# Expert passes of 96 token slots instead of 128, in a two-layer hybrid trunk on one core

## The chip, the core and the metric

One core of one Trainium2 chip. The time is the device time of one execution in microseconds (us). Beside it stands one profiled execution, from which all rows are taken. Engines: PE is TensorE (PEld its weight loads), DVE is VectorE, ACT is ScalarE, POOL is GpSimd, SP is the engine that issues most transfers.

## The reference

Two layers over one sequence of 256 tokens of width 1024, float32. Layer 0 is dilated window attention beside a bidirectional RWKV-7 mixer, and a dense SwiGLU. Layer 1 is a short gated convolution beside a chunked DeltaNet, and then eight SwiGLU experts of inner width 3584, of which each token uses two:

```python
def moe_swiglu(h, router, w_gate, w_up, w_down):
    logits = (h @ router).astype(jnp.float32)
    probs = jax.nn.softmax(logits, axis=-1)
    top_p, top_i = lax.top_k(probs, TOP_K)                 # 2 of 8
    top_p = top_p / jnp.sum(top_p, axis=-1, keepdims=True)
    gates = jnp.einsum('bsk,bske->bse', top_p, one_hot(top_i, N_EXPERTS))
    out = jnp.zeros_like(h)
    for e in range(N_EXPERTS):
        out = out + gates[..., e:e + 1] * swiglu(h, w_gate[e], w_up[e], w_down[e])
    return out                       # swiglu: (silu(h @ w_gate) * (h @ w_up)) @ w_down
```

256 tokens with two experts each make 512 places, 64 for an expert on average. All other parts of the two layers stand ahead of this stage and are not touched.

## The kernel before

The experts run one after another, each on a block of up to 128 token slots. DVE's `select` (L1960 on) compares a row of slot numbers (`iot`) with each token's rank among its expert's tokens; the 0/1 matrix `sel` has a column per slot. For expert 0 `gather` (L2876 on) forms the token block by products with `sel`. For the others PE's `next_rows` gets the row numbers, POOL fetches these rows by an indirect transfer into `xtok`, and `turn_rows` (L2893 on) turns them with eight transposes. DVE weighs the block with the norm's gains (`weigh_tokens`, L1999), ACT rounds it (L1185) and DVE forms the remainder (L2008); `xgs` holds both parts.

**Products.** A float32 product is made of three products in a rounded type: high x high, high x low, low x high (`product`, L2872 to L2874). The tokens are the loaded side, 128 columns; 512 columns of weights stream. The result has a partition per token slot.

**The belt of weights.** An expert has 42 halves of 1 MB (7 chunks of the inner width; gate, up and down; two halves each), in the order gate j, up j, down j-1. SP fills a ring of seven halves, each as soon as DVE has finished with the half that was there. For each half ACT writes the rounded weights (L1219) into one of three stages `wst`, DVE the remainder (L2046), and PE runs twelve products on it. ACT may begin a half only when PE has done with the half three places before.

**Inside an expert.** After gate j and up j ACT applies silu (L1204) and DVE multiplies (L2030) into `ehr`, [slots, 512]. `turn` (L2928 on) turns it back with four transposes (L2931): the block is the loaded side, the identity streams. ACT rounds the turned block (L1207), DVE forms the remainder (L2034), and `down` uses both as its loaded side. ACT and DVE do all this on their one queue, between the splits of halves, at places written out by hand (`duties`): the copy of turn j-1 and silu j go ahead of the same split; the weighing of the next expert's tokens and their split go ahead of the last two.

**Around an expert.** ACT copies the result times the gate (L1171), and POOL adds it by row to a sum in HBM with an indirect transfer. The last expert's result is put in place by products with `selT`, split in two parts (L2908, L2909).

**Further pass.** If an expert has more than 128 tokens, a flag computed ahead of the experts makes every engine run all experts once more on the tokens of higher rank, after the output of the first pass has been stored.

Of the kernel before, what the change touches and what calls it, by code (L numbers as in the profile page):

```python
# [40 lines left out]
BLK = 16  # L41
LEV0 = 4
# [55 lines left out]
def hybrid_trunk(nc, A, out):  # L98
# [19 lines left out]
    with ctx:  # L118
# [399 lines left out]
        def _(sp):  # L518
# [96 lines left out]
        def _(pool):  # L615
            chain = [0]

            def link(ins):
# [88 lines left out]
            if UPTO >= 4:  # L707

                def move_rows(ps):

                    for a in range(TT + 1):
                        pool.dma_start(xsum[P * a:P * a + P, :], x_sb[:, a % TT, :]).then_inc(rows_added, 16)
                    for e in range(NE):
                        if e:
                            pool.wait_ge(ey_hi, 2 * (NE * ps + e))
                            pool.wait_ge(rows_added, 16 * (ADDED * ps + TT + 1 + e - 1))
                            pool.indirect_dma_start(xsum, bass.IndirectOffsetOnAxis(row_now[:, 0:1], 0), ysb, None,
                                                    compute_op=ADD).then_inc(rows_added, 16)
# [17 lines left out]
                with pool.If(pool.value_load(flag[0:1, 0:1], min_val=0, max_val=1) > 0):  # L736
                    pool.wait_ge(stored, 64)
                    move_rows(1)
                    pool.wait_ge(rows_moved, 16 * (MOVED + 2 * (NE - 1)))
# [4 lines left out]
        def _(act):  # L744
# [384 lines left out]
            if UPTO >= 4:  # L1129
# [35 lines left out]
                def result(ps, i, at):  # L1165
# [4 lines left out]
                    for n in range(2):  # L1170
                        act.activation(ysb[:, 512 * n:512 * n + 512], B[4 + n][:, :], ACT.Copy,  # L1171
                                       scale=gate_now[:, 0:1]).then_inc(ey_hi, 1)

                def last_result(ps):

                    act.wait_ge(rows_added, 16 * ADDED * (ps + 1))
                    for n in range(2):
                        act.wait_ge(half_ps, used_half(NE - 1, ps, PER - 2 + n))
                        act.activation(ysb_h[:, 512 * n:512 * n + 512], B[4 + n][:, :], ACT.Copy).then_inc(ey_hi, 1)

                def split_tokens(ps, i, nxt):

                    for r in range(2):
                        act.wait_ge(xg_sb, i * 2 + 2 * (nxt + NE * ps) + r + 1)
                        act.activation(xgs[:, 0, 4 * r:4 * r + 4, :], xg[:, 4 * r:4 * r + 4, :], ACT.Copy).then_inc(x_hi, 1)  # L1185

                def expert(ps, i, at, last_one=False):
# [3 lines left out]
                    def duty(what, j):  # L1191
# [6 lines left out]
                        elif what == "gates":  # L1198
                            if last_one:
                                act.wait_ge(st_ps, ps + 1)  # L1200
                                act.activation(selT, B[3][:, 0:TT * P], ACT.Copy).then_inc(st_sb, 1)
                        elif what == "silu":
                            act.wait_ge(half_ps, used_half(i, ps, at * PER + at_half["gate", j, 1]))
                            act.activation(esil[:, j % 2, :], B[j % 2][:, :], ACT.Silu).then_inc(eg_act, 1)  # L1204
# [27 lines left out]
                with act.If(act.value_load(flag[0:1, 0:1], min_val=0, max_val=1) > 0):  # L1232
                    all_experts(1)
# [3 lines left out]
        def _(dve):  # L1237
# [679 lines left out]
            if UPTO >= 4:  # L1917
# [49 lines left out]
                def low_result(ps, n):  # L1967
# [3 lines left out]
                    dve.tensor_tensor(ysb_l[:, c], B[4 + n][:, :], ysb_h[:, c].bitcast(F32), SUB).then_inc(ey_lo, 1)  # L1971
# [23 lines left out]
                def weigh_tokens(ps, i, nxt):  # L1995

                    for r in range(2):
                        dve.wait_ge(xg_ps, i * 2 + (2 * nxt + 2 * NE * ps + r + 1))
                        dve.tensor_tensor(xg[:, 4 * r:4 * r + 4, :], B[1 + 2 * r][:, :].rearrange("p (k s) -> p k s", k=4),  # L1999
                                          cols[:, fw + 4 * r:fw + 4 * r + 4].unsqueeze(2).to_broadcast([P, 4, P]),  # L2000
                                          MUL).then_inc(xg_sb, 1)

                def split_tokens(ps, i, nxt):

                    for r in range(2):
                        v = slice(4 * r, 4 * r + 4)
                        dve.wait_ge(x_hi, i * 2 + (2 * (nxt + NE * ps) + r + 1))
                        dve.tensor_tensor(xgs[:, 1, v, :], xg[:, v, :], xgs[:, 0, v, :].bitcast(F32), SUB).then_inc(x_lo, 1)  # L2008

                def expert(ps, i, at, last_one=False):  # L2010

                    def duty(what, j):
# [14 lines left out]
                        elif what == "product":  # L2027
                            dve.wait_ge(eg_act, i * NC_E + (NC_E * (at + NE * ps) + 1 + j))
                            dve.wait_ge(half_ps, used_half(i, ps, at * PER + at_half["up", j, 1]))
                            dve.tensor_tensor(ehr[:, j % 2, :], B[2 + j % 2][:, :], esil[:, j % 2, :],  # L2030
                                              MUL).then_inc(eh_rdy, 1)
                        elif what == "turned":
                            dve.wait_ge(ht_hi, i * NC_E + (NC_E * (at + NE * ps) + 1 + j))
                            dve.tensor_tensor(ehs[:, j % 2, 1], B[6 + j % 2][:, :].rearrange("p (k s) -> p k s", k=4),  # L2034
                                              ehs[:, j % 2, 0].bitcast(F32), SUB).then_inc(ht_lo, 1)
# [27 lines left out]
                dve.tensor_scalar(flag[:, :], cntf, float(P), None, ALU.is_gt).then_inc(flag_rdy, 1)  # L2063
                all_experts(0)
                link(dve.tensor_scalar(rank, rank, float(P), None, SUB))
                dve.wait_ge(flag_rdy, 1)
                with dve.If(dve.value_load(flag[0:1, 0:1], min_val=0, max_val=1) > 0):
                    dve.wait_ge(stored, 64)
                    dve.wait_ge(rows_moved, 16 * (MOVED + NE - 1))
                    select(slice(0, 1))  # L2070
                    all_experts(1)
# [3 lines left out]
        def _(pe):  # L2075
# [779 lines left out]
            if UPTO >= 4:  # L2855
# [20 lines left out]
                def gather(ps, i, at):  # L2876

                    pe.wait_ge(sel_rdy, i + (at + NE * ps + 1))
                    for k in range(KT):
                        for a in range(TT):  # L2880
                            last = pe.matmul(B[1 + 2 * (k // 4)][:, P * (k % 4):P * (k % 4) + P],
                                             xn[:, a, P * k:P * k + P], sel[:, a, :], start=(a == 0), stop=(a == TT - 1))
# [19 lines left out]
                def combine(ps, banks):  # L2902

                    for n in range(2):
                        pe.wait_ge(ey_lo, 2 * ps + n + 1)
                        for a in range(TT):
                            o, c = B[banks[2 * n + a]][:, :], slice(512 * n, 512 * n + 512)
                            pe.matmul(o, selT[:, P * a:P * a + P], ysb_h[:, c], start=True, stop=False)  # L2908
                            pe.matmul(o, selT[:, P * a:P * a + P], ysb_l[:, c],  # L2909
                                      start=False, stop=True).then_inc(cmb_ps, 1)  # L2910

                def expert(ps, i, at, last_one=False):

                    def project(kind, j):
                        o = B[j % 2 + (0 if kind == "gate" else 2)][:, :]
                        for h in range(2):
# [6 lines left out]
                            for k in range(4):  # L2923
                                last = product(o, xgs[:, 0, 4 * h + k, :], xgs[:, 1, 4 * h + k, :], r,
# [3 lines left out]
                    def turn(j):  # L2928
                        pe.wait_ge(eh_rdy, i * NC_E + (NC_E * (at + NE * ps) + 1 + j))
                        for k in range(EC // P):  # L2930
                            last = pe.transpose(B[6 + j % 2][:, P * k:P * k + P], ehr[:, j % 2, P * k:P * k + P],  # L2931
                                                ident[:, :])
                        last.then_inc(ht_ps, 1)

                    def down(j, halves=(0, 1)):
# [4 lines left out]
                        for h in halves:  # L2940
                            r = at_half["down", j, h]
                            pe.wait_ge(w_lo, i * PER + (PER * (at + NE * ps) + r + 1))
                            for n in range(2):
                                for k in range(2):
                                    last = product(B[4 + n][:, :], ehs[:, j % 2, 0, 2 * h + k, :],
                                                   ehs[:, j % 2, 1, 2 * h + k, :], r,
# [4 lines left out]
                    def down_halves(j):  # L2951
# [3 lines left out]
                        for n in range(2):  # L2955
                            for h in range(2):
                                for k in range(2):
                                    last = product(B[4 + n][:, :], ehs[:, j % 2, 0, 2 * h + k, :],
                                                   ehs[:, j % 2, 1, 2 * h + k, :], at_half["down", j, h],
# [43 lines left out]
                with pe.If(pe.value_load(flag[0:1, 0:1], min_val=0, max_val=1) > 0):  # L3003
                    all_experts(1)
# [40 lines left out]
```

## Time and profile before

| | |
|---|---|
| median of 3 runs | 1657.68 us (1657.66 to 1659.2) |
| the profiled execution | 1658.72 us, of which its span 1656.6 us |
| PE busy | 1627.0 us (98%), loads 1332.5 us |
| DVE busy | 1228.2 us (74%) |
| ACT busy | 983.9 us (59%) |
| POOL busy | 81.8 us (5%) |
| granted TensorE clock, mean | 0.994 of full speed |
| transfers | 440.39 MB, 266 GB/s over the span |

A matmul's end is modelled, and its time holds a fixed latency that overlaps its neighbours; what a stream of matmuls costs is read from the distance of their starts. A row `x4` merges four instructions, from the first start to the last end.

### The profile page before, as it was taken

How to read it: one execution, taken by the hardware profiler on the slowest of the kernel's cores; microseconds unless marked ns; L12 is line 12 of the kernel's file. 1: busy time of each engine (PE TensorE's matmuls, PEld its weight loads, DVE VectorE, ACT ScalarE, POOL GpSimd, SP SyncE). 2: the span in 40 equal slices, each digit the busy share in tenths (PEclk: the TensorE clock that was granted, in tenths of full speed). 3: DMA queues.
4: the chain of work that ended last, by engine and by line, in shares of the span. 5: the costliest groups of instructions: out<-in, count | busy, mean ns of one | idle time of the engine just before them, and what ended most of it. 6: DMA issues, size and time to landing. Idle time of an engine off the chain costs nothing.

```text
span 1656.6 us, 21902 instructions
## 1 busy us (share of the span) xinstructions
PE 1627.0 (98%) x8446; PEld 1332.5 (80%) x8446; DVE 1228.2 (74%) x1203; ACT 983.9 (59%) x955; POOL 81.8 (5%) x110
## 2 busy tenths in 40 slices
PE   8999999999999999999999999999999999999997
PEld 4868995999988875788788788888888888888886
DVE  6578655445423673888988988888888888988886
ACT  3356333433444432677777777777777777777774
POOL 2005120000000020000000000000000000000000
PEclk9999999999999999999999999999999999999999
DMA  6411014455443211899999999999999999999993
GB/s 249 111 63 38 1 52 152 155 201 188 147 168 132 102 51 54 350 422 397 358 382 380 363 388 363 373 378 363 385 368 363 390 379 356 387 369 349 412 377 116
DMA packets 102340, 440.39 MB, mean 266 GB/s; under 512 B 11114, under 2 KB 34942, under 8 KB 59262
## 3 DMA queue, kind: packets, MB, share of 16 engines
q1 hardware_dynamic: 99102, 427.90, 68.2%
q0 software_dynamic: 3168, 11.54, 2.3%
q8 instruction: 47, 0.77, 0.2%
q14 instruction: 23, 0.19, 0.0%
HBM read 431.54 MB, written 7.86 MB: 265 GB/s over the span
## 4 chain that ended last, share of the span: by engine, by line
PE 89%; DVE 6%; ACT 2%; issue 2%; DMA 0%; SPq 0%; DVEq 0%; ACTq 0%
PE bank L2872 16%; PE bank L2874 16%; PE bank L2873 16%; PE bank L2644 5%; PE bank L2574 4%; PE bank L2575 4%; PE bank L2573 4%; DVE split L2046 3%; PE bank L2154 3%; PE bank L2807 2%; PE bank L2118 2%; PE bank L2543 2%; ACT split L1219 2%; PE bank L2337 1%; PE bank L2931 1%
## 5 line engine op out<-in xcount | busy, mean ns | idle before, releaser
L2046 DVE TENSOR_TENSOR split<-ring,split 128x2048 fp32r<-128x2048 f32 x336 | 762.0, 2289 | 115.5 <-ACT split L1219 112.2
L1219 ACT ACTIVATE split<-ring 128x2048 fp32r<-128x2048 f32 x336 | 637.6, 1918 | 165.2 <-PE bank L2874 165.2
L2872 PE MATMUL bank<-split 128*128 128x512 f32 x896 | 354.3, 395 | 2.3 <-DVE split L2046 1.3
L2874 PE MATMUL bank<-split 128*128 128x512 f32 x896 | 349.4, 390 | 0.0
L2873 PE MATMUL bank<-split 128*128 128x512 f32 x896 | 348.6, 389 | 0.0
L2872 PEld LDWEIGHTS bank<-split 128*128 128x128 f32 x896 | 168.3, 188 | 38.9 <-DVE split L2046 4.2
L2874 PEld LDWEIGHTS bank<-split 128*128 128x128 f32 x896 | 168.2, 188 | 35.7
L2873 PEld LDWEIGHTS bank<-split 128*128 128x128 f32 x896 | 168.4, 188 | 33.0
L2872 PE MATMUL bank<-split,ehr_ 128*128 128x512 f32 x448 | 182.7, 408 | 4.3 <-DVE split L2046 4.3
L2874 PE MATMUL bank<-split,ehr_ 128*128 128x512 f32 x448 | 175.7, 392 | 0.0
L2873 PE MATMUL bank<-split,ehr_ 128*128 128x512 f32 x448 | 175.4, 391 | 0.0
L1690 DVE TENSOR_TENSOR ringr<-ring,split 128x2048 fp32r<-128x2048 f32 x33 | 75.3, 2292 | 85.9 <-ACT split L1001 85.9
L2574 PE MATMUL bank<-ringr,split 128*128 128x256 f32 (+1 forms) x440 | 134.1, 305 | 0.0
L2872 PEld LDWEIGHTS bank<-split,ehr_ 128*128 128x128 f32 x448 | 84.4, 188 | 34.8 <-DVE split L2046 11.4
L1001 ACT ACTIVATE split<-ring 128x2048 fp32r<-128x2048 f32 x33 | 62.7, 1915 | 81.8 <-DMA ring<-in_ev_ffn_up 46.4
L2573 PE MATMUL bank<-ehr_,split 128*128 128x256 f32 x352 | 99.8, 284 | 2.1 <-DVE ringr L1256 2.1
L2874 PEld LDWEIGHTS bank<-split,ehr_ 128*128 128x128 f32 x448 | 84.5, 189 | 18.8
L2575 PE MATMUL bank<-ehr_,ringr 128*128 128x256 f32 x352 | 99.0, 281 | 0.0
L2873 PEld LDWEIGHTS bank<-split,ehr_ 128*128 128x128 f32 x448 | 84.7, 189 | 15.7
L2644 PE MATMUL bank<-scr,ring 128*128 128x256 f32 x384 | 87.9, 383 | 0.3 <-issue 0.3
L2574 PEld LDWEIGHTS bank<-ringr,split 128*128 128x128 f32 x440 | 83.3, 189 | 3.8
L2644 PEld LDWEIGHTS bank<-scr,ring 128*128 128x128 f32 x384 | 71.3, 190 | 9.9 <-ACT scr L810 0.7
(529 smaller groups left out, 1872.5 us busy)
## 6 DMA issues: line engine op xcount, KB each, us to landing
ring<-in_od_moe_gate SPq DMA_DIRECT2D x112, 1024.0 KB, 7.3
ring<-in_od_moe_up SPq DMA_DIRECT2D x112, 1024.0 KB, 7.3
ring<-in_od_moe_down SPq DMA_DIRECT2D x112, 1024.0 KB, 7.2
ring<-in_od_w_in SPq DMA_DIRECT2D x7, 2048.0 KB, 7.7
ring<-in_ev_ffn_gate SPq DMA_DIRECT2D x11, 1024.0 KB, 5.4
ring<-in_ev_ffn_up SPq DMA_DIRECT2D x11, 1024.0 KB, 7.9
ring<-in_ev_w_in SPq DMA_DIRECT2D x5, 2048.0 KB, 9.0
ring<-in_ev_ffn_down SPq DMA_DIRECT2D x5, 2048.0 KB, 7.8
```

The source lines that it names most:

```text
L1001: act.activation(homes[q % NHOME], ring[:, v], ACT.Copy).then_inc(pc_hi, 1)
L1219: act.activation(wst[:, r % NSTAGE, 0, :], ring[:, (r % NHALF) * HALF:(r % NHALF + 1) * HALF], ACT.Copy).then_inc(w_hi, 1)
L1690: dve.tensor_tensor(ringr[:, v], ring[:, v], homes[q % NHOME].bitcast(F32), SUB).then_inc(pc_lo, 1)
L2046: dve.tensor_tensor(wst[:, r % NSTAGE, 1, :], ring[:, (r % NHALF) * HALF:(r % NHALF + 1) * HALF], wst[:, r % NSTAGE, 0, :].bitcast(F32), S ...
L2154: last = pe.matmul(B[6 + m % 2][:, SEQ * i:SEQ * i + SEQ], w8[:, k, P * f:P * f + P], hT[:, k, :], start=(k == 0), stop=(k == KT - 1))
L2573: pe.matmul(o, sh, mh, start=start, stop=False, skip_group_check=True)
L2574: pe.matmul(o, sh, ml, start=False, stop=False, skip_group_check=True)
L2575: return pe.matmul(o, sl, mh, start=False, stop=stop, skip_group_check=True)
L2644: last = pe.matmul(B[t % 2][:, SEQ * f:SEQ * f + SEQ], w8[:, k, c:c + P], hT[:, k, :], start=(k == 0), stop=(k == KT - 1))
L2872: pe.matmul(o, hi, wh, start=start, stop=False)
L2873: pe.matmul(o, hi, wl, start=False, stop=False)
L2874: return pe.matmul(o, lo, wh, start=False, stop=stop)
```

## The change

A pass has 96 slots (`CAP`), and the flag sends the kernel through two further passes instead of one when an expert has more than 96 tokens; three passes of 96 hold 256 tokens. Slot numbers from 96 on are set to a value that no rank takes, so `sel` keeps its 128 columns and its last 32 are empty. Products load 96 columns; turns, gathered rows and what follows them on ACT and DVE run over 96 of each 128 columns; indirect transfers move 96 rows. Results have 96 partitions.

```diff
+CAP = 96
+PASSES = -(-SEQ // CAP)
...
 SP
-                    sp.wait_ge(stored, 64)
-                    expert_pass(1)
-                    store(1)
-                    sp.wait_ge(stored, 128)
+                    for ps in range(1, PASSES):
+                        sp.wait_ge(stored, 64 * ps)
+                        expert_pass(ps)
+                        store(ps)
+                    sp.wait_ge(stored, 64 * PASSES)
...
 POOL
-            pool.iota(iot[:, :], pattern=[[1, P]], base=0, channel_multiplier=0,
+            pool.iota(iot[:, 0:CAP], pattern=[[1, CAP]], base=0, channel_multiplier=0,
                       allow_small_or_imprecise_dtypes=True)
+            pool.memset(iot[:, CAP:P], -2.0 * P * PASSES)
...
-  pool.indirect_dma_start(xsum, bass.IndirectOffsetOnAxis(row_now[:, 0:1], 0), ysb, None,
+  pool.indirect_dma_start(xsum, bass.IndirectOffsetOnAxis(row_now[0:CAP, 0:1], 0), ysb[0:CAP], None,
...
-  pool.indirect_dma_start(xtok, None, xrows, bass.IndirectOffsetOnAxis(row_next[:, 0:1], 0)
+  pool.indirect_dma_start(xtok[0:CAP], None, xrows, bass.IndirectOffsetOnAxis(row_next[0:CAP, 0:1], 0)
...
 ACT (result copies, silu, selT: partitions 0:CAP)
-  act.activation(xgs[:, 0, 4 * r:4 * r + 4, :], xg[:, 4 * r:4 * r + 4, :], ACT.Copy).then_inc(x_hi, 1)
+  act.activation(xgs[:, 0, 4 * r:4 * r + 4, 0:CAP], xg[:, 4 * r:4 * r + 4, 0:CAP], ACT.Copy).then_inc(x_hi, 1)
...
-  act.activation(ehs[:, j % 2, 0], B[6 + j % 2][:, :].rearrange("p (k s) -> p k s", k=4),
+  act.activation(ehs[:, j % 2, 0, :, 0:CAP],
+                 B[6 + j % 2][:, :].rearrange("p (k s) -> p k s", k=4)[:, :, 0:CAP],
                  ACT.Copy).then_inc(ht_hi, 1)
...
 DVE (product, low_result: partitions 0:CAP; weigh_tokens, split_tokens, turned: columns 0:CAP of each 128)
-  dve.tensor_tensor(xgs[:, 1, v, :], xg[:, v, :], xgs[:, 0, v, :].bitcast(F32), SUB).then_inc(x_lo, 1)
+  dve.tensor_tensor(xgs[:, 1, v, 0:CAP], xg[:, v, 0:CAP], xgs[:, 0, v, 0:CAP].bitcast(F32), SUB).then_inc(x_lo, 1)
...
-                dve.tensor_scalar(flag[:, :], cntf, float(P), None, ALU.is_gt).then_inc(flag_rdy, 1)
+                dve.tensor_scalar(flag[:, :], cntf, float(CAP), None, ALU.is_gt).then_inc(flag_rdy, 1)
                 all_experts(0)
-                link(dve.tensor_scalar(rank, rank, float(P), None, SUB))
                 dve.wait_ge(flag_rdy, 1)
...
+                    for ps in range(1, PASSES):
+                        link(dve.tensor_scalar(rank, rank, float(CAP), None, SUB))
...
 PE (gather: 96 columns of sel stream; combine: partitions 0:CAP)
-  last = pe.transpose(B[1 + 2 * (k // 4)][:, P * (k % 4):P * (k % 4) + P],
-                      xtok[:, P * k:P * k + P], ident[:, :])
+  last = pe.transpose(B[1 + 2 * (k // 4)][:, P * (k % 4):P * (k % 4) + CAP],
+                      xtok[0:CAP, P * k:P * k + P], ident[0:CAP, 0:CAP])
...
-  last = product(o, xgs[:, 0, 4 * h + k, :], xgs[:, 1, 4 * h + k, :], r,
+  last = product(o, xgs[:, 0, 4 * h + k, 0:CAP], xgs[:, 1, 4 * h + k, 0:CAP], r,
...
-  last = pe.transpose(B[6 + j % 2][:, P * k:P * k + P], ehr[:, j % 2, P * k:P * k + P],
-                      ident[:, :])
+  last = pe.transpose(B[6 + j % 2][:, P * k:P * k + CAP],
+                      ehr[0:CAP, j % 2, P * k:P * k + P], ident[0:CAP, 0:CAP])
...
-  last = product(B[4 + n][:, :], ehs[:, j % 2, 0, 2 * h + k, :], ehs[:, j % 2, 1, 2 * h + k, :], r,
+  last = product(B[4 + n][0:CAP, :], ehs[:, j % 2, 0, 2 * h + k, 0:CAP], ehs[:, j % 2, 1, 2 * h + k, 0:CAP], r,
```

## Rows read from the trace of the kernel before

**Rows 1.** The page: the chain that ended last, by engine.
```profile
PE 89%; DVE 6%; ACT 2%; issue 2%; DMA 0%; SPq 0%; DVEq 0%; ACTq 0%
```

**Rows 2.** Stretches: length; busy us and (count) by engine; granted clock; DMA share; GB/s.
```profile
668.00:676.00 8.00, 5.85 (x33) 5.29 (x33) 7.34 (x21) 3.72 (x3) 0.00 (x0) 0.79 1.03 412
1400.00:1500.00 100.00, 99.49 (x447) 80.92 (x446) 87.79 (x56) 73.11 (x49) 2.57 (x2) 1.00 0.98 373
```

**Rows 3.** Groups from 700 to 1640 us: busy us, mean ns | idle before, releaser.
```profile
L2046 DVE TENSOR_TENSOR split<-ring,split 128x2048 fp32r<-128x2048 f32 x328 | 744.0, 2289 | 112.5 <-ACT split L1219 109.2
L1219 ACT ACTIVATE split<-ring 128x2048 fp32r<-128x2048 f32 x327 | 620.7, 1918 | 162.1 <-PE bank L2874 162.1
...
L2034 DVE TENSOR_TENSOR ehr_<-bank,ehr_ 128x512 fp32r<-128x512 f32 x55 | 37.6, 684 | 0.0
```

**Rows 4.** PE in order of time, 913 to 927 us: start, us, instruction.
```profile
913.85 0.39 PE L2874 MATMUL bank<-split,ehr_ 128*128 128x512 f32 x1
...
914.47 0.40 PE L2873 MATMUL bank<-split,ehr_ 128*128 128x512 f32 x1
...
916.75 0.39 PE L2874 MATMUL bank<-split,ehr_ 128*128 128x512 f32 x1
...
917.80 0.39 PE L2873 MATMUL bank<-split,ehr_ 128*128 128x512 f32 x1
```

**Rows 5.** Groups of loads (partitions*columns, partitions x elements): busy us, mean ns | idle.
```profile
L2873 PEld LDWEIGHTS bank<-split 128*128 128x128 f32 x896 | 168.4, 188 | 33.0
...
L2356 PEld LDWEIGHTS bank<-arena 64*64 64x64 f32 x48 | 3.1, 134 | 0.6 <-ACT arena L944 0.4
...
L2682 PEld LDWEIGHTS bank<-xn,small 128*8 128x8 f32 x16 | 1.4, 90 | 2.1 <-issue 0.3
```

**Rows 6.** PE in order of time, 1640 to 1645 us.
```profile
1641.38 0.63 PE L2872 MATMUL bank<-split,ehr_ 128*128 128x512 f32 x1
...
1643.94 0.63 PE L2872 MATMUL bank<-split,ehr_ 128*128 128x512 f32 x1
```

**Rows 7.** PE in order of time, 1000 to 1030 us.
```profile
1005.28 0.60 PE L2931 MATMUL bank<-ident,arena 128*128 128x128 f32 x4
...
1005.94 0.39 PE L2873 MATMUL bank<-split 128*128 128x512 f32 x1
...
1028.10 1.03 PE L2897 MATMUL bank<-ident,arena 128*128 128x128 f32 x8
...
1029.21 0.39 PE L2873 MATMUL bank<-split,ehr_ 128*128 128x512 f32 x1
```

**Rows 8.** Groups of matmuls: two transposes (loaded partitions*columns, result).
```profile
L2110 PE MATMUL bank<-ident,vecrows 100*128 100x100 f32 x1 | 0.4, 429 | 0.0
...
L2111 PE MATMUL bank<-ident,vecrows 48*128 48x48 f32 x1 | 0.3, 339 | 0.0
```

**Rows 9.** PE in order of time, 959 to 962 us.
```profile
960.15 0.39 PE L2874 MATMUL bank<-split 128*128 128x512 f32 x1
...
960.71 0.39 PE L2873 MATMUL bank<-split,ehr_ 128*128 128x512 f32 x1
```

**Rows 10.** ACT and DVE in order of time, 954 to 961 us.
```profile
955.11 0.60 ACT L1207 ACTIVATE ehr_<-bank 128x512 fp32r<-128x512 f32 x1 [1.24 <-PE bank L2931]
...
958.03 4.50 DVE L2046 TENSOR_TENSOR split<-ring,split 128x2048 fp32r<-128x2048 f32 x2 [1.24 <-ACT split L1219]
```

**Rows 11.** DVE in order of time, 901 to 928 us.
```profile
909.92 1.28 DVE L1999 TENSOR_TENSOR arena<-bank,cols 128x512 f32<-128x512 f32 x2
...
913.32 0.69 DVE L2034 TENSOR_TENSOR ehr_<-bank,ehr_ 128x512 fp32r<-128x512 f32 x1
913.92 1.28 DVE L2008 TENSOR_TENSOR split<-arena,split 128x512 fp32r<-128x512 f32 x2
915.12 6.69 DVE L2046 TENSOR_TENSOR split<-ring,split 128x2048 fp32r<-128x2048 f32 x3
```

**Rows 12.** PE in order of time, 671 to 679 us.
```profile
671.70 5.44 PE L2881 MATMUL bank<-arena,xn 128*128 128x128 f32 x32 [0.70 <-DVE arena L1964]
```

More of the change, by code:

```diff
@@ L1170, in result @@
                     for n in range(2):
-                        act.activation(ysb[:, 512 * n:512 * n + 512], B[4 + n][:, :], ACT.Copy,
-                                       scale=gate_now[:, 0:1]).then_inc(ey_hi, 1)
+                        act.activation(ysb[0:CAP, 512 * n:512 * n + 512], B[4 + n][0:CAP, :], ACT.Copy,
+                                       scale=gate_now[0:CAP, 0:1]).then_inc(ey_hi, 1)
                 def last_result(ps):
@@ L1178, in last_result @@
                         act.wait_ge(half_ps, used_half(NE - 1, ps, PER - 2 + n))
-                        act.activation(ysb_h[:, 512 * n:512 * n + 512], B[4 + n][:, :], ACT.Copy).then_inc(ey_hi, 1)
+                        act.activation(ysb_h[0:CAP, 512 * n:512 * n + 512], B[4 + n][0:CAP, :], ACT.Copy).then_inc(ey_hi, 1)
                 def split_tokens(ps, i, nxt):
@@ L1200, in duty @@
                                 act.wait_ge(st_ps, ps + 1)
-                                act.activation(selT, B[3][:, 0:TT * P], ACT.Copy).then_inc(st_sb, 1)
+                                act.activation(selT[0:CAP], B[3][0:CAP, 0:TT * P], ACT.Copy).then_inc(st_sb, 1)
                         elif what == "silu":
                             act.wait_ge(half_ps, used_half(i, ps, at * PER + at_half["gate", j, 1]))
-                            act.activation(esil[:, j % 2, :], B[j % 2][:, :], ACT.Silu).then_inc(eg_act, 1)
+                            act.activation(esil[0:CAP, j % 2, :], B[j % 2][0:CAP, :], ACT.Silu).then_inc(eg_act, 1)
                         elif what == "turned":
                             act.wait_ge(ht_ps, i * NC_E + (NC_E * (at + NE * ps) + 1 + j))
-                            act.activation(ehs[:, j % 2, 0], B[6 + j % 2][:, :].rearrange("p (k s) -> p k s", k=4),
+                            act.activation(ehs[:, j % 2, 0, :, 0:CAP],
+                                           B[6 + j % 2][:, :].rearrange("p (k s) -> p k s", k=4)[:, :, 0:CAP],
                                            ACT.Copy).then_inc(ht_hi, 1)
@@ L1232, in _ @@
                 with act.If(act.value_load(flag[0:1, 0:1], min_val=0, max_val=1) > 0):
-                    all_experts(1)
+                    for ps in range(1, PASSES):
+                        all_experts(ps)
         @block.vector
@@ L2062, in _ @@
                 link(dve.tensor_reduce(cntf, B[4][:, 16:24], AX.X, MAX))
-                dve.tensor_scalar(flag[:, :], cntf, float(P), None, ALU.is_gt).then_inc(flag_rdy, 1)
+                dve.tensor_scalar(flag[:, :], cntf, float(CAP), None, ALU.is_gt).then_inc(flag_rdy, 1)
                 all_experts(0)
-                link(dve.tensor_scalar(rank, rank, float(P), None, SUB))
                 dve.wait_ge(flag_rdy, 1)
                 with dve.If(dve.value_load(flag[0:1, 0:1], min_val=0, max_val=1) > 0):
[L2068 to L2071, printed above, removed]
+                    for ps in range(1, PASSES):
+                        link(dve.tensor_scalar(rank, rank, float(CAP), None, SUB))
+                        dve.wait_ge(stored, 64 * ps)
+                        dve.wait_ge(rows_moved, 16 * (MOVED + ps * (NE - 1)))
+                        select(slice(0, 1))
+                        all_experts(ps)
         @block.tensor
@@ L2880, in gather @@
                         for a in range(TT):
-                            last = pe.matmul(B[1 + 2 * (k // 4)][:, P * (k % 4):P * (k % 4) + P],
-                                             xn[:, a, P * k:P * k + P], sel[:, a, :], start=(a == 0), stop=(a == TT - 1))
+                            last = pe.matmul(B[1 + 2 * (k // 4)][:, P * (k % 4):P * (k % 4) + CAP],
+                                             xn[:, a, P * k:P * k + P], sel[:, a, 0:CAP], start=(a == 0), stop=(a == TT - 1))
                         if k % 4 == 3:
@@ L2907, in combine @@
                             o, c = B[banks[2 * n + a]][:, :], slice(512 * n, 512 * n + 512)
-                            pe.matmul(o, selT[:, P * a:P * a + P], ysb_h[:, c], start=True, stop=False)
-                            pe.matmul(o, selT[:, P * a:P * a + P], ysb_l[:, c],
+                            pe.matmul(o, selT[0:CAP, P * a:P * a + P], ysb_h[0:CAP, c], start=True, stop=False)
+                            pe.matmul(o, selT[0:CAP, P * a:P * a + P], ysb_l[0:CAP, c],
                                       start=False, stop=True).then_inc(cmb_ps, 1)
@@ L2914, in project @@
                     def project(kind, j):
-                        o = B[j % 2 + (0 if kind == "gate" else 2)][:, :]
+                        o = B[j % 2 + (0 if kind == "gate" else 2)][0:CAP, :]
                         for h in range(2):
@@ L2944, in down @@
                                 for k in range(2):
-                                    last = product(B[4 + n][:, :], ehs[:, j % 2, 0, 2 * h + k, :],
-                                                   ehs[:, j % 2, 1, 2 * h + k, :], r,
+                                    last = product(B[4 + n][0:CAP, :], ehs[:, j % 2, 0, 2 * h + k, 0:CAP],
+                                                   ehs[:, j % 2, 1, 2 * h + k, 0:CAP], r,
                                                    slice(D * k + 512 * n, D * k + 512 * n + 512),
@@ L2957, in down_halves @@
                                 for k in range(2):
-                                    last = product(B[4 + n][:, :], ehs[:, j % 2, 0, 2 * h + k, :],
-                                                   ehs[:, j % 2, 1, 2 * h + k, :], at_half["down", j, h],
+                                    last = product(B[4 + n][0:CAP, :], ehs[:, j % 2, 0, 2 * h + k, 0:CAP],
+                                                   ehs[:, j % 2, 1, 2 * h + k, 0:CAP], at_half["down", j, h],
                                                    slice(D * k + 512 * n, D * k + 512 * n + 512),
@@ L3003, in _ @@
                 with pe.If(pe.value_load(flag[0:1, 0:1], min_val=0, max_val=1) > 0):
-                    all_experts(1)
+                    for ps in range(1, PASSES):
+                        all_experts(ps)
 _INS = ["x", "positions", "ev_w_in", "ev_w1", "ev_w2", "ev_a1", "ev_a2", "ev_g1", "ev_g2", "ev_w_out", "ev_ffn_gate",
```

20 lines of the change are left out of this document (11 added, 9 removed).

## The prediction

> **What bounds the kernel now.** I read the chain of work first: TensorE (PE) holds 89% of it, VectorE (DVE) 6%, ScalarE (ACT) 2%, and no transfer has a share [rows 1]. The stretches say where the change can act. The experts fill the second half of the span; there PE is busy throughout while DVE stands at 88%, ACT at 73%, and the weights stream at 373 GB/s [rows 2]. The groups of that stage show the belt: each megabyte of weights is rounded by ACT (L1219, 1918 ns), its remainder is formed by DVE (L2046, 2289 ns), and then twelve products use it. All of ACT's idle time ahead of L1219 ends with a product of PE, none with a transfer, so the data is there early [rows 3]. The belt turns at PE's pace: in a plain run ten products take 2.28 us, 0.228 us each [rows 4]. Twelve make 2.73 us against DVE's 2.29, and that margin is thin: where DVE or ACT has extra work between two splits, PE does wait for a split. So two things can save time: PE's own transposes, and the narrow work on ACT and DVE that lies in those waits.
>
> **Does the shorter pass suffice?** The second and third passes run only if an expert has more than 96 tokens. Routed by the reference on its own inputs, the eight experts get 51, 51, 63, 66, 62, 59, 95 and 65. The fullest fits by one. I take one pass, as before.
>
> **The products.** There are 8 experts x 42 halves x 12 = 4032. Their moving side stays 512 weight columns; only the loaded token side goes from 128 to 96 columns. The load hides: it takes 188 ns, less than the spacing of 228. Loads of 8, 64 and 128 columns take 90, 134 and 188 ns: 83 ns and 0.82 ns per column, so 96 columns should load in 162 ns [rows 5]. A hidden load that is 26 ns shorter saves nothing by itself, so I take 0. The other end: in a stretch at half clock six products take 2.56 us, 0.427 each [rows 6]; half of that, for the full clock, is 0.213, so the 0.228 us hold 14 ns that the moving of 512 columns does not explain. No row shows such a product with fewer loaded columns. If those 14 ns belong to the load and shrink with its columns, 32/128 of them, 3.5 ns x 4032 = 14 us, are gained; if they vanished, 56 us. I stay at 0, because the same loads at half clock need not add anything. The Trainium skill ("TensorE: Matmul & The Clock Gate", Back-to-back issue gap) has the spacing of load-and-product pairs set by both operations together; by it the 14 us would be had, and the rows neither show nor exclude that.
>
> **The turns.** A turn is four transposes. The first of one starts at 1005.28 and the second product behind it at 1005.94, where one spacing, 0.228, would do without them: 0.43 us, 0.108 per transpose [rows 7]. What streams is the identity, whose columns fall from 128 to 96. That this side sets the time is seen in two transposes that both load 128 columns and stream 100 and 48: 429 and 339 ns [rows 8]. So 32/128 of 0.108 = 27 ns is saved per transpose. 8 experts x 7 turns x 4 x 27 ns = 6.0 us. The turning of the gathered rows is eight transposes: 1029.21 - 1028.10 - 0.23 = 0.88 us [rows 7]; it happens seven times, 7 x 8 x 27 ns = 1.5 us. **7.5 us** from PE itself. The bound below is 0, if the unchanged 128 loaded columns set the pace; rows 8 speak against it.
>
> **The wait inside an expert.** From 960.15 to 960.71 two spacings take 0.56 us instead of 0.456: PE loses 0.10 us [rows 9]. What is late is a chain that begins with the turn: ACT copies the turned block (L1207 at 955.11, 600 ns), silu, split, DVE's split (958.03 + 2.29 = 960.32), and then PE goes on [rows 9, 10]. The copy shrinks from 512 to 384 elements; an element of ACT costs (1918 - 600)/1536 = 0.86 ns, so it saves 110 ns [rows 3, 10]. The turn's own saving moves PE and chain alike. A load may start 0.12 us after the product before it (0.228 less 128 x 0.82 ns) without harm; this one is 0.22 late, will be 0.11 late, and the shorter load frees 0.026 more. So the wait goes: 0.10 us, four times in an expert (behind the second to fifth turn; behind the others small PE work lies in between), 8 experts: **3.3 us**. Without the copy's saving it stays.
>
> **The seam between experts.** Two waits. From 913.85 to 914.47, 0.62 us for two spacings: 0.16 lost, on DVE's remainder of the last turn (L2034, ends 914.0). From 916.75 to 917.80, 1.05 us: 0.59 lost, on the split that starts at 915.12 [rows 4, 11]. DVE does not idle between these pieces, so all that shrinks on it counts. An element of DVE costs (2289 - 684)/1536 = 1.04 ns, 128 of them 134 ns [rows 3]. Ahead of the first wait lie two token weighings (L1999) and L2034: 0.40 us; ahead of the second also two token splits (L2008): 0.67 [rows 11]. In front of both stands the ACT copy of the turn before, 0.11. PE in the same stretch comes 0.22 (rows) + 0.11 (turn) = 0.33 us sooner. First wait: 0.28 late, + 0.33 - 0.51 = 0.10, under the 0.146 that is then free: gone, 0.16 us. Second: 0.71 late, PE sooner by 0.33 + 0.16, the chain by 0.78: 0.42 late, so 0.27 lost instead of 0.59: 0.32 us. ACT's own way to that split (turn, copy, two token splits of 110 ns less each) comes 0.66 sooner, with about 0.1 to spare as an estimate, so it agrees. 7 seams x 0.48 = **3.4 us**. A third wait, behind ACT's result copies, starts from PE and holds only work of unchanged width: 0.
>
> **The first gather.** 32 pieces take 5.44 us [rows 12], in a stretch with a granted clock of 0.79 [rows 2]. They stream 96 columns instead of 128, and the first weighing and splits behind them are narrower by 0.4 us in all. Between 0 and 1.36 + 0.4 us; I take **0.6**, low, since their loads keep 128 columns.
>
> **At nothing.** Silu, product, result copies and the last combination keep their 512 elements; fewer partitions are not fewer elements per partition. The gathers and adds by row move a quarter less, but an expert's 115 us of products hide them; uncovered they would delay the turning of rows. POOL gets a short memset at the start, where the chain has no POOL [rows 1]. The subtraction on rank goes into the branch, from behind the last combination. The third pass is skipped like the second.
>
> **Sum.** 7.5 + 3.3 + 3.4 + 0.6 = 14.8 us. The profiled execution took 1658.72 us (span 1656.6 and 2.1 around it): 1643.9. The median of the runs shown is 1.04 us lower, 1657.68: **1642.9 us**. With the waits' and the gather's 7.3 us between a quarter and one and a half times that, 1639 to 1648.
>
> **Rivals.**
> - *Waits absorb it.* ACT and DVE may not get faster where a block is read as pieces of 96 out of 128. Then the waits keep their size and at the seam grow by PE's 0.33 us: 7 x 0.33 = 2.3 of the 7.5 us are lost: 1652. For it: no row has such a stride. Against: elements set the times of rows 3. 15%.
> - *The load is part of the spacing.* 14 us more: 1629. 9%.
> - *The transfers become the bound.* An expert's 42 MB must come 1.5% faster. For it: the engines' busy share of 0.98. Against: 412 GB/s just before, 10% more than the stage draws [rows 2]. Then no change: 1657.7. 5%.
> - *Slower: the narrower load costs more per column.* If it lost a quicker way of reading, at twice 0.82 ns a column it would take 83 + 96 x 1.64 = 240 ns, 12 more than the spacing that hides it: x 4032 = 48 us, 1691. It decides from 1.5 ns a column. Against: the loads of 8, 64 and 128 columns lie on one line [rows 5], so no row shows two rates. The Trainium skill (same page, Weight-path perf modes) has fast weight load on when the number of weights is 128 and the type is not FP32; by that rule these loads would lose it, if they have it, which no row shows. 4%.
> - *It doesn't do what it says: the further passes run.* Two more stages of at least 8 x 42 x 2.73 = 917 us: 3480 or more. It decides from the 97th token of one expert. 3%.
>
> **Chances.** Forecast 64%. The range takes in the forecast and the absorbed case, and a part of the way to the faster rival: 1633 to 1652.5, 80%. A measurement of this kernel can tell about 0.2%, 3.3 us, from no change. Faster by more: 64 + 15 + 9 = 88%, less one for a forecast much too large: 87%. Within: 5 + 1 = 6%. Slower: 4 + 3 = 7%.
>
> **What would show it.** Transposes spaced 0.081 us instead of 0.108; L1207 at 490 ns, L2034, L1999 and L2008 at 550; products still at 0.228; the wait behind the middle turns gone, the larger seam wait about halved; an expert's period shorter by 1.7 to 1.9 us. I would be wrong if the products' spacing moves, if transposes keep 0.108, or if the waits stay although ACT and DVE got shorter.

## The result and the profile after

The changed kernel takes 1652.17 us (median of 5 runs, 1650.77 to 1652.96), the kernel before in the same comparison 1659.2 (5 runs, 1657.66 to 1660.85). The ratio is 0.9956, 95% interval 0.9945 to 0.9967: 7.0 us faster, beyond what could be told from no change, inside the range, and less than half of the 14.8 us forecast. The profiled execution went from 1658.72 to 1651.48 us.

The changed kernel's page, the chain by engine, and two stretches (length; busy us and count of PE, PEld, DVE, ACT, POOL; granted clock; DMA share; GB/s), beside [rows 1, 2]:

```profile
PE 95%; DVE 2%; ACT 1%; DMA 0%; issue 0%; SPq 0%; ACTq 0%; DVEq 0%
```

```profile
668.00:676.00 8.00, 5.85 (x31) 5.06 (x30) 7.28 (x23) 4.14 (x4) 0.00 (x0) 0.79 1.04 426
1400.00:1500.00 100.00, 99.89 (x450) 70.31 (x449) 86.43 (x55) 73.64 (x48) 7.09 (x2) 1.00 0.98 380
```

PE now holds 95% of the chain instead of 89%, DVE 2% instead of 6%: less of the chain runs through DVE. These shares do not say what a product costs; the distance of starts below does.

Groups of the changed kernel's expert stage (busy us, mean ns | idle before), beside [rows 3, 5]. The ACT copy is now L1212 (was L1207), the remainder of a turn L2042 (L2034), weighing L2006 (L1999), token split L2016 (L2008); products are L2882 to L2884:

```profile
L2055 DVE TENSOR_TENSOR split<-ring,split 128x2048 fp32r<-128x2048 f32 x328 | 744.1, 2288 | 116.1 <-ACT split L1225 112.6
...
L2042 DVE TENSOR_TENSOR ehr_<-bank,ehr_ 128x384 fp32r<-128x384 f32 x55 | 30.3, 551 | 0.0
L1212 ACT ACTIVATE ehr_<-bank 128x384 fp32r<-128x384 f32 x55 | 27.1, 493 | 68.5 <-PE bank L2941 68.5
L2883 PEld LDWEIGHTS bank<-split 128*96 128x96 f32 x866 | 139.8, 161 | 55.8
...
L725 POOL DMA_INDIRECT arena<-xrows,row_next x7 | 35.8, 5111 | 134.6 <-DVE row_next L1991 134.2 <-issue 0.3
...
L2016 DVE TENSOR_TENSOR split<-arena,split 128x384 fp32r<-128x384 f32 x14 | 7.1, 545 | 0.0
L2006 DVE TENSOR_TENSOR arena<-bank,cols 128x384 f32<-128x384 f32 x14 | 7.0, 543 | 0.0
```

The narrow pieces are as short as their elements: 493 ns on ACT (forecast 490), 551 and 545 on DVE (550); a block read as pieces of 96 out of 128 costs no more per element. The load takes 161 ns (162). POOL's indirect gather spans 5.11 us, although it fetches 96 rows; with 128 rows it spanned 1.07 in the kernel before. Why is not shown. Nothing waited for it: in all seven seams the turning of the gathered rows starts 0.23 us, one plain spacing, after the product ahead of it. The gather in the kernel before:

```profile
L721 POOL DMA_INDIRECT arena<-xrows,row_next x7 | 7.5, 1069 | 134.4 <-DVE row_next L1984 134.1 <-issue 0.3
```

PE in order of time, changed kernel, 904 to 925 us (the seam), beside [rows 4, 7]:

```profile
905.94 0.39 PE L2884 MATMUL bank<-split 128*96 128x512 f32 x1
906.17 0.82 PE L2907 MATMUL bank<-ident,arena 96*128 96x96 f32 x8
907.07 0.39 PE L2883 MATMUL bank<-split,ehr_ 128*96 128x512 f32 x1
...
910.16 0.40 PE L2883 MATMUL bank<-split,ehr_ 128*96 128x512 f32 x1
...
915.22 0.40 PE L2884 MATMUL bank<-split,ehr_ 128*96 128x512 f32 x1
915.63 0.47 PE L2882 MATMUL bank<-split,ehr_ 128*96 128x512 f32 x1
915.94 0.39 PE L2883 MATMUL bank<-split,ehr_ 128*96 128x512 f32 x1
...
923.76 0.40 PE L2884 MATMUL bank<-split 128*96 128x512 f32 x1
924.28 0.47 PE L2882 MATMUL bank<-split 128*96 128x512 f32 x1
924.59 0.39 PE L2883 MATMUL bank<-split 128*96 128x512 f32 x1
```

From 910.16 to 915.22 there are 22 spacings of 0.230 us with nothing lost: the first seam wait is gone. Behind it two spacings take 0.72 us, 0.26 lost; before it was 0.59. The third wait, 0.83 us for the two spacings from 923.76, is still there.

PE in order of time, changed kernel, 952 to 960 us (inside an expert), beside [rows 9]:

```profile
952.72 0.49 PE L2941 MATMUL bank<-ident,arena 96*128 96x96 f32 x4
953.28 0.39 PE L2883 MATMUL bank<-split 128*96 128x512 f32 x1
...
958.34 0.40 PE L2884 MATMUL bank<-split 128*96 128x512 f32 x1
958.57 0.39 PE L2882 MATMUL bank<-split,ehr_ 128*96 128x512 f32 x1
958.80 0.39 PE L2883 MATMUL bank<-split,ehr_ 128*96 128x512 f32 x1
```

The wait behind the turn is gone as well. But 953.28 to 958.34 is 22 spacings in 5.06 us: again 0.230, where a plain run before had 0.228 as printed [rows 4].

**The account.** The starts of all 2016 products of four whole experts (between 904 and 1390 us) split an expert's period into three parts: spacings (486 per expert, each counted at the mean of those under 250 ns), segments around transposes and PE's other small work (from the product ahead to the second one behind), and waits (what spacings over 250 ns have above that mean). Per expert in us, differences against before:

| | spacing, ns | spacings | transposes | waits | period |
|---|---|---|---|---|---|
| before | 227.7 | | | 1.66 in 10 places | 120.84 |
| after | 230.1 | +1.17 | -0.96 | -1.04, 4 places left | 120.00 (-0.84) |

All that was forecast to shrink inside an expert's period shrank. What was forecast to stay moved: 2.4 ns per product, 4032 products, 9.7 us.

### The profile page after: what moved, and what is told of

Read it like the earlier page. It is cut to its first block, busy times and chain, and to the rows that moved or that the text cites. A ratio compares the mean times of both kernels' runs of the same rounds, so it can differ in the third digit from the quotient of the medians.

```text
span 1649.4 us, 21901 instructions
## 1 busy us (share of the span) xinstructions
PE 1622.8 (98%) x8446; PEld 1223.2 (74%) x8446; DVE 1217.0 (74%) x1202; ACT 980.3 (59%) x955; POOL 109.2 (7%) x111
## 4 chain that ended last, share of the span: by engine, by line
PE 95%; DVE 2%; ACT 1%; DMA 0%; issue 0%; SPq 0%; ACTq 0%; DVEq 0%
PE bank L2882 18%; PE bank L2884 18%; PE bank L2883 18%; PE bank L2654 5%; PE bank L2584 4%; PE bank L2585 4%; PE bank L2583 4%; PE bank L2164 3%; PE bank L2817 2%; PE bank L2128 2%; PE bank L2553 2%; PE bank L2347 1%; PE bank L2372 1%; PE bank L2941 1%; DVE split L2055 1%; PE bank L2142 1%
## 5 line engine op out<-in xcount | busy, mean ns | idle before, releaser
L2882 PE MATMUL bank<-split 128*96 128x512 f32 x896 | 354.3, 395 | 1.4 <-DVE split L2016 0.7
L2884 PE MATMUL bank<-split 128*96 128x512 f32 x896 | 351.1, 392 | 0.0
L2883 PE MATMUL bank<-split 128*96 128x512 f32 x896 | 351.0, 392 | 0.0
L2882 PEld LDWEIGHTS bank<-split 128*96 128x96 f32 x896 | 144.6, 161 | 62.4 <-DVE split L2055 3.7
L2884 PEld LDWEIGHTS bank<-split 128*96 128x96 f32 x896 | 144.5, 161 | 61.6
L2883 PEld LDWEIGHTS bank<-split 128*96 128x96 f32 x896 | 144.7, 161 | 57.6
L2882 PE MATMUL bank<-split,ehr_ 128*96 128x512 f32 x448 | 178.0, 397 | 2.1 <-DVE split L2055 2.0
L2884 PE MATMUL bank<-split,ehr_ 128*96 128x512 f32 x448 | 176.2, 393 | 0.0
L2883 PE MATMUL bank<-split,ehr_ 128*96 128x512 f32 x448 | 176.1, 393 | 0.0
L2882 PEld LDWEIGHTS bank<-split,ehr_ 128*96 128x96 f32 x448 | 72.6, 162 | 37.4 <-issue 4.3
L2884 PEld LDWEIGHTS bank<-split,ehr_ 128*96 128x96 f32 x448 | 72.5, 162 | 31.0
L2883 PEld LDWEIGHTS bank<-split,ehr_ 128*96 128x96 f32 x448 | 72.7, 162 | 27.1
```

Of the source, the lines that this page charges most:

```text
L2882: pe.matmul(o, hi, wh, start=start, stop=False)
L2883: pe.matmul(o, hi, wl, start=False, stop=False)
L2884: return pe.matmul(o, lo, wh, start=False, stop=stop)
```

## The experiments

**One part each: the loaded columns and the narrow copies.** The first experiment keeps everything of the change but loads 128 columns in the products. The 32 more belong to no token; the first expert is done at full width so that all are initialised. The second puts only the 96-column load, and with it 96 result rows, into the kernel before. The third has 128 columns loaded, turns of 96, and ACT's and DVE's copies at 128.

```diff
 # first experiment, against the changed kernel
+LW = 128
+wide = lambda at: CAP if at else P
...
-  last = product(o, xgs[:, 0, 4 * h + k, 0:CAP], xgs[:, 1, 4 * h + k, 0:CAP], r,
+  last = product(o, xgs[:, 0, 4 * h + k, 0:LW], xgs[:, 1, 4 * h + k, 0:LW], r,
...
 # second, against the kernel before
+LW = 96
...
-  last = product(o, xgs[:, 0, 4 * h + k, :], xgs[:, 1, 4 * h + k, :], r,
+  last = product(o, xgs[:, 0, 4 * h + k, 0:LW], xgs[:, 1, 4 * h + k, 0:LW], r,
...
 # third, against the first
-  act.activation(ehs[:, j % 2, 0, :, 0:wide(at)],
-                 B[6 + j % 2][:, :].rearrange("p (k s) -> p k s", k=4)[:, :, 0:wide(at)],
+  act.activation(ehs[:, j % 2, 0], B[6 + j % 2][:, :].rearrange("p (k s) -> p k s", k=4),
...
```

> The changed kernel, but products load all 128 token columns again (the first expert runs at full width, so that the spare columns hold zeros); turns and the work of ACT and DVE stay at 96 for the other seven. Theory A, the 96 loaded columns themselves put the products 2 to 3 ns further apart: the spacing is back at 226 to 227 ns in plain runs, and the time falls to about 1646 us (before less the predicted 14.8, and 1.5 given back by the first expert). Theory B, the spacing comes from elsewhere in the change (the rhythm of the narrower pieces on ACT and DVE, or the waits that are gone): the spacing stays at 229 to 232 ns and the time at about 1653 us.

> The kernel before, with only the products narrowed to 96 loaded columns and 96 result rows; all else is 128 wide. Theory A: spacing 229 to 232 ns, 4032 x 2.4 ns = 9.6 us lost, of which the waits behind the turns, which get shorter as PE gets later, give back some 3: about 6 us slower than before. Theory B: spacing 226 to 227 ns and the time of before, within 1 us.

> Turns stream 96 columns and products load 128, but the copies, weighings and splits of ACT and DVE run over 128 columns as before (what lies in the last 32 is not used). If the narrow work on ACT and DVE is what removed the waits: the wait behind the middle turns is back at about 0.1 us, the large one at the seam at 0.6 us or more, and of PE's own 7.5 us about 5 are left: some 5 us faster than before, 8 slower than with narrow copies. If the waits go because PE's turns got shorter: the same time as with narrow copies, about 1646 us.

Measured beside 17 runs of the kernel before (1658.22):

| | us | ratio, 95% | spacing, ns | spacings | transposes | waits | period |
|---|---|---|---|---|---|---|---|
| first | 1645.19 | 0.9915, 0.9902 to 0.9928 | 227.4 | -0.11 | -0.73 | -0.87 | 119.12 (-1.72) |
| second | 1661.91 | 1.0020, 1.0012 to 1.0029 | 230.2 | +1.24 | +0.01 | -0.67 | 121.43 (+0.59) |
| third | 1651.31 | 0.9960, 0.9948 to 0.9972 | 227.6 | -0.05 | -0.73 | +0.07 | 120.13 (-0.71) |

PE in order of time, the first experiment, a plain run:

```profile
965.91 0.39 PE L2885 MATMUL bank<-split 128*128 128x512 f32 x1
...
968.86 0.39 PE L2886 MATMUL bank<-split 128*128 128x512 f32 x1
```

Thirteen spacings in 2.95 us, 0.227. The second experiment has the same stretch at 0.230:

```profile
965.68 0.39 PE L2875 MATMUL bank<-split,ehr_ 128*96 128x512 f32 x1
...
968.67 0.39 PE L2873 MATMUL bank<-split,ehr_ 128*96 128x512 f32 x1
```

So the 96-column load alone, without any other part, makes the products slower, and giving it up brings the rest of the gain. The second experiment lost 3.7 us where about 6 were expected, since its waits shrank by 0.67 us per expert, 5.4 us in all, instead of some 3: when PE goes slower, ACT and DVE are late by less. The first is faster than both kernels.

The third experiment, PE in order of time at the seam, has the waits of [rows 4] back:

```profile
912.60 0.39 PE L2882 MATMUL bank<-split,ehr_ 128*128 128x512 f32 x1
913.11 0.49 PE L2880 MATMUL bank<-split,ehr_ 128*128 128x512 f32 x1
...
915.74 0.39 PE L2882 MATMUL bank<-split,ehr_ 128*128 128x512 f32 x1
916.43 0.50 PE L2880 MATMUL bank<-split,ehr_ 128*128 128x512 f32 x1 [0.30 <-DVE split L2053]
```

In its account (the table above) the segments around the turns are all that shrank by more than 0.05 us; the narrow copies are worth 1651.31 - 1645.19 = 6.1 us.

**How the spacing goes with the columns.** The first experiment's kernel with 120, 112 and 104 columns; then the changed kernel with 64, 32 and 8, which leaves the tokens of higher slots out of its products; and the changed kernel with blocks of 96 packed without gaps.

```diff
+LW = 120   # or 112, 104, 64, 32, 8
...
 # packed
-  xgs = split[:, NSTAGE * 2 * HALF:NSTAGE * 2 * HALF + KT * SEQ].rearrange("p (t k s) -> p t k s", t=2, k=KT)
+  xgs = split[:, NSTAGE * 2 * HALF:NSTAGE * 2 * HALF + KT * 2 * CAP].rearrange("p (t k s) -> p t k s", t=2, k=KT)
...
```

> As the kernel with 128 loaded columns, but 120. If every column that is left out costs alike (32 of them cost 2.4 to 3.4 ns in plain runs), the plain spacing is 227.5; if only a full load runs at 227, it is 229 to 232, as at 96.

> 112 loaded columns. Each column alike: 228.3 ns; only the full load fast: 229 to 232 ns.

> 104 loaded columns. Each column alike: 229.2 ns; only the full load fast: 229 to 232 ns.

> The changed kernel with 64 loaded columns and 64 result rows in the products; what belongs to tokens in slots 64 to 95 is left out of the products. Each column alike: 233 ns and about 1662 us; only the full load fast: 229 to 232 ns and about 1652 us. If it is the load's columns as such that cost, less of them would give 214 to 222 ns.

> The changed kernel with 32 loaded columns and 32 result rows in the products; what belongs to the other token slots is left out of the products. If the 14 ns above 213 belong to the load and shrink with its columns: 217 ns, about 1600 us. If they belong to the stream of 512 columns, or come from each load once whatever its size: 224 to 232 ns.

> The same with 8 loaded columns and 8 result rows. Load's columns: 214 ns. Stream, or once per load: 224 to 232 ns. Against 32 and 64 columns it also shows whether anything is left that depends on the count.

> The changed kernel with the loaded blocks packed: they lie 96 elements apart instead of 128 (the same 96 columns, other start addresses). If the place of the loaded blocks in the memory sets the spacing, it leaves 230; if the count of loaded columns sets it, it stays at 229 to 232 ns and the time within 1.5 us of the changed kernel's.

One run each; the kernel before took 1660.11 beside the first four and 1659.3 beside the others. A single time can lie some 2.5 us off (the kernel before ranged from 1656.77 to 1661.76 in 14 runs), so the spacing is what to read; executions with the same width and place agree in it within 0.3 ns (227.4 to 227.7 in the kernel before, the first and the third experiment, 230.1 and 230.2 in the changed kernel and the second experiment):

| columns | 120 | 112 | 104 | 64 | 32 | 8 | 96 packed |
|---|---|---|---|---|---|---|---|
| us | 1663.94 | 1651.53 | 1649.37 | 1647.87 | 1653.84 | 1650.17 | 1656.53 |
| spacing, ns | 233.3 | 229.5 | 229.3 | 230.0 | 231.5 | 229.7 | 231.8 |

PE in order of time, with 120 and with 8 columns:

```profile
967.44 0.40 PE L2884 MATMUL bank<-split 128*120 128x512 f32 x1
...
968.84 0.39 PE L2884 MATMUL bank<-split 128*120 128x512 f32 x1
```

```profile
966.08 0.40 PE L2883 MATMUL bank<-split 128*8 128x512 f32 x1
...
968.40 0.39 PE L2884 MATMUL bank<-split 128*8 128x512 f32 x1
```

Six spacings of 0.233, and ten of 0.232 in this stretch. There is no slope. 120 columns are the slowest, slower than the kernel before and above what either expectation gave, and 8 columns, a sixteenth of the load, are in the mean still above 128. So no part of the spacing shrinks with the load, and the loss is not so much per column left out; in the mean the full block is the exception.

The mean with 8 columns hides two rhythms. Of the 129 halves between 904 and 1390 us that nothing interrupts, 44 go at 0.227 and 81 at 0.231, and the change from one to the other mostly comes at an interruption, here a turn:

```profile
929.37 0.39 PE L2883 MATMUL bank<-split 128*8 128x512 f32 x1
...
937.31 0.39 PE L2885 MATMUL bank<-split 128*8 128x512 f32 x1
937.54 0.49 PE L2942 MATMUL bank<-ident,arena 96*128 96x96 f32 x4
...
939.02 0.40 PE L2885 MATMUL bank<-split 128*8 128x512 f32 x1
...
943.18 0.40 PE L2885 MATMUL bank<-split 128*8 128x512 f32 x1
```

Ahead of the turn 35 spacings take 7.94 us, 0.227, as with 128 columns; behind it 18 take 4.16, 0.231. So a narrow block does not rule the fast rhythm out. With 32 to 120 columns at the old place no such half went below 228.8 ns per product.

Packed blocks, whose starts lie 96 elements apart, were slower than blocks of 96 at every 128, which made the place a suspect.

**The place of the loaded block.** 128 columns, then 96, with the loaded blocks moved by 32 elements for gate and up; the second block buffer lies behind the first, so those of down move by twice as much, 64.

```diff
+SHIFT = 32
...
-  xgs = split[:, NSTAGE * 2 * HALF:NSTAGE * 2 * HALF + KT * SEQ].rearrange("p (t k s) -> p t k s", t=2, k=KT)
-  ehs = ehr_[:, :].rearrange("p (b t k s) -> p b t k s", b=2, t=2, k=4)
+  xgs = split[:, NSTAGE * 2 * HALF + SHIFT:NSTAGE * 2 * HALF + KT * SEQ + SHIFT].rearrange("p (t k s) -> p t k s", t=2, k=KT)
+  ehs = ehr_[:, SHIFT:SHIFT + 2 * 2 * 4 * P].rearrange("p (b t k s) -> p b t k s", b=2, t=2, k=4)
```

> The kernel with 128 loaded columns, but the loaded blocks start 32 elements further on in their tiles, with the tiles behind them moved along. If 128 columns as such keep the spacing at 226 to 227 ns, nothing changes: about 1645 us. If the rhythm of loads and streams is set by places as well as counts: mean spacing anywhere from 227 to 233 ns, 1645 to 1665 us.

> The changed kernel with the same shift. If 96 columns as such rule the fast rhythm out: 229 to 232 ns and about 1652 us. If places matter as well: anywhere from 227 to 233 ns, 1641 to 1663 us.

Beside 14 runs of the kernel before (1658.96): with 128 columns 1658.42 us, ratio 0.9996 (0.9986 to 1.0006), so the first experiment's whole gain is gone by moving the blocks; with 96 columns 1653.55, ratio 0.9963 (0.9949 to 0.9977). PE in order of time, 128 columns moved:

```profile
965.84 0.39 PE L2887 MATMUL bank<-split,ehr_ 128*128 128x512 f32 x1
...
966.52 0.40 PE L2887 MATMUL bank<-split,ehr_ 128*128 128x512 f32 x1
966.75 0.40 PE L2885 MATMUL bank<-split 128*128 128x512 f32 x1
...
968.85 0.39 PE L2885 MATMUL bank<-split 128*128 128x512 f32 x1
```

Down's products (with `ehr_`), moved by 64, keep 0.227; gate's, moved by 32, go at 2.10/9 = 0.233 in the same execution. Two sizes more, on either side, and 96 columns moved by 64, one run each:

```diff
-SHIFT = 32
+SHIFT = 64   # or 16; down's blocks move by twice that
```

> 128 loaded columns, blocks of gate and up moved by 64 elements, those of down by 128. If starts in steps of 64 elements keep the fast rhythm: 227 to 228 ns in both, about 1645 us. If any move loses it: 230 to 233 in gate and up, about 1658 us.

> 128 loaded columns, blocks of gate and up moved by 16 elements, those of down by 32. If starts in steps of 64 are wanted: 230 to 233 ns in both, about 1662 us. If only the move by exactly 32 hurt gate and up: gate and up 227, down 230 or more.

> 96 loaded columns, blocks moved by 64 and 128 elements. If 96 columns lose the fast rhythm wherever the blocks start: 229 to 232 ns, about 1653 us. If only the start counts, in steps of 64: the 230 of the changed kernel within 0.3.

| columns | gate and up moved by | spacing, ns | down moved by | spacing, ns | us |
|---|---|---|---|---|---|
| 128 | 0 | 227.2 | 0 | 227.9 | 1645.19 |
| 128 | 64 | 227.3 | 128 | 228.1 | 1643.6 |
| 128 | 32 | 232.5 | 64 | 227.8 | 1658.42 |
| 128 | 16 | 233.3 | 32 | 232.3 | 1663.76 |
| 96 | 0 | 230.1 | 0 | 230.1 | 1652.17 |
| 96 | 64 | 230.1 | 128 | 230.1 | 1651.84 |
| 96 | 32 | 231.3 | 64 | 230.2 | 1653.55 |

The kernel before took 1659.54 beside the moves by 64 and 16. PE in order of time, moved by 16 (down's products, then gate's):

```profile
965.77 0.40 PE L2887 MATMUL bank<-split,ehr_ 128*128 128x512 f32 x1
...
967.15 0.40 PE L2887 MATMUL bank<-split,ehr_ 128*128 128x512 f32 x1
967.39 0.39 PE L2885 MATMUL bank<-split 128*128 128x512 f32 x1
...
968.78 0.39 PE L2885 MATMUL bank<-split 128*128 128x512 f32 x1
```

Only the loaded blocks moved (the streamed weights lie where they lay), the loads still take 188 ns, and yet both kinds of product are slow, 0.230 and 0.232 here. So, of the blocks tried, the mean stays at 227 to 228 ns where the loaded block is full, 128 columns, and starts where it did or 64 or 128 elements from there; with either condition broken it is 2 to 6 ns higher. This is a rule of the mean in these kernels and not of every product, as the fast halves with 8 columns show.

## Why the forecast was wrong

- **Does the shorter pass suffice:** right. PE has 8446 matmuls before and after, so one pass ran.
- **The turns, 7.5 us:** right. The row of eight transposes went from 1.03 us [rows 7] to 0.82, 26 ns each (27 forecast); the segments shrank by 0.96 us per expert, 6.0/8 + 1.5/7 = 0.96 as forecast. At the old pace of the products (first and third experiment) they shrank by 0.73 only; why is not shown.
- **The waits, 3.3 and 3.4 us:** right in place and size. The forecast comes to 3.3/8 + 3.4/7 = 0.90 us per expert; at the old pace of the products (first experiment) 0.87 came, and the third experiment shows that it is the narrow copies that bring it. In the changed kernel it was 1.04, since its products are slower. The third wait, forecast to give 0, shrank from 0.48 us to 0.36. Its lines before:

```profile
925.53 0.39 PE L2874 MATMUL bank<-split 128*128 128x512 f32 x1
926.13 0.50 PE L2872 MATMUL bank<-split 128*128 128x512 f32 x1 [0.21 <-DVE split L2046]
926.47 0.39 PE L2873 MATMUL bank<-split 128*128 128x512 f32 x1
```

- **The first gather, 0.6 us:** mis-sized. The 32 pieces take 5.41 us, not 5.44 [rows 12]: 96 streamed columns in place of 128 gave nothing at this place. From the gather's start to the first product it was 678.65 - 672.13 = 6.52 us against 678.52 - 671.70 = 6.82 before, 0.3 from the narrower work behind. But the gather itself started 0.43 later, so the first product did not come sooner.

```profile
672.13 5.41 PE L2891 MATMUL bank<-arena,xn 128*128 128x96 f32 x32 [0.70 <-DVE arena L1971]
...
678.65 0.47 PE L2882 MATMUL bank<-split 128*96 128x512 f32 x1 [0.74 <-DVE split L2016]
```

- **The products, "I take 0": this is the step that failed.** "A hidden load that is 26 ns shorter saves nothing by itself" held. What failed was to take it that a load which stays hidden also costs nothing. The term measured +2.4 ns x 4032 = 9.7 us. Where the forecast bounded it, both ends were gains (0 to 56 us); the loss stood only in a rival with a duration of the load of 240 ns, and the load took 161. The second experiment shows that this term alone makes the kernel slower, the first that without it the change brings 13.0 us, against 14.8 forecast, or 13.3 after the 1.5 that were expected to go to its full-width first expert.
- **The rival that the load is part of the spacing** fell: with 8 columns, whose load takes 89 ns, the mean is 229.7, and its fast stretches go at 0.227, as with 128. The Trainium skill ("TensorE: Matmul & The Clock Gate", Back-to-back issue gap) has both operations set the spacing, and gives about 131 ns for 512 streamed columns in a sustained stream. Here 227 is the least any run held as its mean, and a shorter load did not lower it. The measurement decides.
- **The rival that the narrower load loses a quicker way of reading** had the right sign and the wrong mechanism. The loads of 128, 120, 96, 32 and 8 columns take 188, 181, 161, 109 and 89 ns, on the line of [rows 5], and a full block moved by 16 elements still loads in 188 while its products slow down.
- **The waits absorb it** would have given 1652, almost the time measured. It is not what happened: waits fell by 1.04 us per expert. A forecast of 1652 for that reason would have been right in the number alone.

**What stays open.** Why there are two rhythms, and why a full block moved by 0, 64 or 128 elements holds the faster one, is not shown. The two conditions are not needed for every product: 44 halves with 8 columns go at 0.227, and so do 4 of 117 with 96 columns moved by 32. Nor are they enough: in the kernel before, products of the dense SwiGLU with the same form and 128 loaded columns go at 0.231, at the full granted clock (1.00), though their blocks lie in the same tile `split`, a whole number of 128 elements ahead of the experts'. Their place was not varied. PE in order of time, kernel before, 425 to 428 us:

```profile
424.75 0.39 PE L2575 MATMUL bank<-split 128*128 128x512 f32 x1
...
427.98 0.39 PE L2574 MATMUL bank<-ringr,split 128*128 128x512 f32 x1
```

Fourteen spacings in 3.23 us.

## What to carry to other kernels

Narrow what streams or is copied (transposes, ACT and DVE pieces), and in this kernel keep the loaded side of a product full and where it lies: that is the first experiment, 1645.19 us. Elsewhere the spacing has to be read anew, as the dense SwiGLU shows. When an edit touches an instruction that runs thousands of times, put the terms "a few ns either way" into the sum with both signs, and read the distance of starts, in ns over a run of ten or more, first thing in the new trace. Where a shorter and a longer term nearly cancel, an account of the period by spacings, transposes and waits shows them apart, and the median alone does not. A mean of spacings can itself hide two rhythms, so look at the stretches ahead of and behind an interruption too.

## What of the hardware was unexpected

In the mean, an expert's product of 512 streamed columns goes at 227 to 228 ns behind full loaded blocks at their old place, at 229 to 233 behind blocks of 8 to 120 columns, not in the order of their width, and at 232 to 233 behind full blocks moved by 16 or 32 elements. With 8 columns one execution holds both 0.227 and 0.231, and changes between them mostly at an interruption. Behind a turn, PE slowed by a few ns per product also gives time back elsewhere: of the 1.24 us per expert that the narrow load cost in the second experiment, 0.67 came out of the waits.
